# Other step orders for the head, the first main period and the six periods after it, in a decoder layer on eight cores

### Which function is being tuned?

```python
h = rms_norm(x, mix_pre_norm)                       # 1: token mixer
q_a, k_a, v_a, q_h, f_h, i_h, g_h = split(h @ w_in)
attn = sliding_window_sink_attention(q_a, k_a, v_a, sinks)   # window 128
rec = hgrn2_group(q_h, f_h, i_h, g_h, lower_bounds, out_norm) # linear recurrence
x = x + rms_norm(concatenate([attn, rec]) @ w_out, mix_post_norm)
h = rms_norm(x, ca_pre_norm)                        # 2: cross-attention, 256 memory tokens
x = x + rms_norm(memory_cross_attention(h, rms_norm(mem, mem_norm), wq, wk, wv, wo), ca_post_norm)
u = rms_norm(x, ffn_pre_norm) @ w_up                # 3: gated MLP, d_ff 2816
gate, val = split(causal_depthwise_conv(u, conv_w, width=3) + conv_b)
x = x + rms_norm((gelu(gate) * val) @ w_down, ffn_post_norm)
```

### Which lines change?

Three order tables exchanged.

The same steps stand in FIRST, SECOND and PERIOD, in another order; LAST, and all that a step does, stay. In PERIOD, XL+0 and XL+1 move ahead of the first up-projections, T1+0 comes after ten of these and not after seven, XL+2 and N1+2 stand behind T1+0, ROLL+ moves forward, and at the end T3+1 goes ahead of D-1.8 while N3+2 and N3+3 go behind D-1.10. In FIRST, KEEP (the store of the head's weights) moves forward, and the other steps by a few places.

```diff
 FIRST = """
-    PN.0.0 PN.0.1 PN.0.2 PT.0.0 PT.0.1 PT.0.2 PF.0.0 PF.0.1 PF.0.2 PF.0.3 PKV PI.0.0 PN.1.0 PN.1.1 PI.0.1 PI.0.2
-    KEEP PT.1.0 PK.0.0 PK.0.1 PT.1.1 PN.1.2 PN.1.3 PT.1.2 PT.1.3 PU.0.0 MN.0 MN.1 PF.1.0 PF.1.1 MT.0 PN.2.0
...
-    H4+3 ROLL+ XL.1.0 W+1.0 C2+1 W+1.1 N2+2 C3+0.0 N2+3 T2+2 C3+0.1 T2+3 XL.1.1 N3+0 C1+1.0 C1+1.1 C2+2 C2+3
-    C3+1.0 T3+0 N3+1 C3+1.1 XL.1.2 N3+2 T3+1 N3+3 T3+2 T3+3 XL.1.3
+    PN.0.0 PN.0.1 PN.0.2 PT.0.0 PT.0.1 PT.0.2 PF.0.0 KEEP PF.0.1 PI.0.0 PN.1.0 PF.0.2 PI.0.1 PF.0.3 PN.1.1
+    PN.1.2 PN.1.3 PKV PI.0.2 PK.0.0 PT.1.0 PT.1.1 PT.1.2 PT.1.3 MN.0 PI.1.0 MN.1 PF.1.0 PU.0.0 PI.1.1 PF.1.1
...
+    H3+3 H4+3 C2+0 W+1.0 C2+1 W+1.1 XL.1.0 N2+2 C3+0.0 T2+2 C3+0.1 N2+3 XL.1.1 T2+3 N3+0 C1+1.0 N3+1 T3+0 C1+1.1
+    C2+2 XL.1.2 C2+3 T3+1 C3+1.0 C3+1.1 XL.1.3 N3+2 N3+3 T3+2 T3+3 ROLL+
 """
...
 SECOND = """
-    U-0 N1+0 N1+1 U-22 U-1 U-23 VH-0 V-0 VH-22 V-22 U-2 VH-1 N1+2 U-24 VH-23 V-1 VH-2 T1+0 V-23 U-3 V-2 U-25
...
-    D-0.7 W+1.1 N2+2 D-0.8 N2+3 C3+0.0 D-0.9 D-0.10 DE-0.0 DE-0.1 DE-0.2 ROLL+ DE-0.3 T2+2 C3+0.1 D-1.0 D-1.1
-    T2+3 D-1.2 N3+0 C1+1.0 D-1.3 C1+1.1 D-1.4 C2+2 D-1.5 C2+3 C3+1.0 N3+1 D-1.6 C3+1.1 T3+0 D-1.7 N3+2 N3+3
-    D-1.8 D-1.9 T3+1 D-1.10 DE-1.0 DE-1.1 T3+2 DE-1.2 DE-1.3 FP- FX-0 FX-1 T3+3 FX-2 FX-3
+    N1+0 U-0 N1+1 U-22 VH-0 U-1 VH-22 V-0 U-23 VH-1 V-22 U-2 VH-23 V-1 VH-2 U-24 U-3 V-23 V-2 VH-24 N1+2 T1+0
...
+    T3+0 C1+1.0 D-1.2 D-1.3 C1+1.1 D-1.4 D-1.5 D-1.6 C2+2 C2+3 C3+1.0 D-1.7 C3+1.1 N3+1 D-1.8 N3+2 D-1.9 D-1.10
+    N3+3 DE-1.0 DE-1.1 DE-1.2 T3+1 DE-1.3 FP- FX-0 T3+2 FX-1 T3+3 FX-2 FX-3
 """
...
 PERIOD = """
-    COR- U-0 U-22 U-1 V-0 V-22 U-23 XL+0 V-1 XL+2 U-2 N1+0 U-24 U-3 V-23 XL+1 V-2 V-24 T1+0 N1+1 V-3 U-25 V-25
-    N1+2 U-4 XL+3 T1+1 U-26 N1+3 U-5 T1+2 V-4 U-27 G-2 T1+3 V-26 V-5 U-6 V-27 F+0 V-6 F+1 U-28 G-5 PRa+0 F+2 U-7
-    F+3 U-29 PRa+1 QH+0 QH+1 QH+2 QH+3 V-28 V-7 GH+0 U-8 PRb+0 PRb+1 U-30 V-29 GH+1 U-9 V-8 GH+2 GH+3 H1+0 IV+0
...
-    S1+2.1 G-14 U-39 H2+2 V-17 W+0.0 V-39 U-18 V-18 G-17 W+0.1 U-40 SD+2 U-19 S2+2 N2+0 HA+3 N2+1 U-41 V-40
-    S1+3.0 T2+0 U-20 V-19 V-41 S1+3.1 V-20 T2+1 H3+2 U-42 U-21 H4+2 V-42 SD+3 V-21 U-43 V-43 H1+3 C1+0.0 H2+3
-    D-0.0 D-0.1 D-0.2 C1+0.1 D-0.3 H3+3 D-0.4 C2+0 H4+3 G-20 D-0.5 C2+1 S2+3 ROLL+ D-0.6 W+1.0 G-21 D-0.7 W+1.1
-    D-0.8 N2+2 C3+0.0 N2+3 D-0.9 D-0.10 DE-0.0 DE-0.1 DE-0.2 DE-0.3 T2+2 C3+0.1 D-1.0 T2+3 D-1.1 C1+1.0 D-1.2
-    C1+1.1 D-1.3 D-1.4 C2+2 D-1.5 C2+3 N3+0 C3+1.0 N3+1 D-1.6 C3+1.1 T3+0 N3+2 D-1.7 D-1.8 D-1.9 N3+3 D-1.10
-    DE-1.0 DE-1.1 DE-1.2 DE-1.3 FP- T3+1 FX-0 T3+2 FX-1 T3+3 FX-2 FX-3
+    COR- XL+0 U-0 U-22 XL+1 U-1 U-23 U-2 V-0 V-22 V-1 N1+0 V-23 U-24 U-3 V-2 U-25 V-24 N1+1 V-3 U-4 V-25 U-26
+    XL+3 V-4 T1+0 XL+2 N1+2 U-5 T1+1 N1+3 U-27 T1+2 G-2 V-26 T1+3 V-5 U-6 U-28 V-27 F+0 F+1 PRa+0 F+2 V-6 F+3
+    U-7 PRa+1 QH+0 QH+1 V-28 U-29 V-7 QH+2 QH+3 GH+0 U-8 PRb+0 V-29 U-30 PRb+1 U-9 GH+1 GH+2 GH+3 G-5 HA+0 IV+0
...
+    T2+0 ROLL+ V-19 S1+3.0 V-41 U-42 S1+3.1 H3+2 V-20 T2+1 SD+3 U-21 V-42 H4+2 H1+3 V-21 U-43 V-43 H2+3 C1+0.0
+    D-0.0 D-0.1 C1+0.1 D-0.2 D-0.3 H3+3 S2+3 H4+3 C2+0 D-0.4 G-20 G-21 D-0.5 W+1.0 D-0.6 D-0.7 C2+1 W+1.1 N2+2
+    D-0.8 C3+0.0 N2+3 D-0.9 D-0.10 DE-0.0 DE-0.1 DE-0.2 T2+2 DE-0.3 C3+0.1 D-1.0 D-1.1 T2+3 N3+0 D-1.2 C1+1.0
+    T3+0 D-1.3 C1+1.1 D-1.4 D-1.5 C2+2 D-1.6 C2+3 N3+1 C3+1.0 D-1.7 C3+1.1 T3+1 D-1.8 D-1.9 D-1.10 N3+2 DE-1.0
+    DE-1.1 DE-1.2 DE-1.3 FP- FX-0 T3+2 N3+3 FX-1 T3+3 FX-2 FX-3
 """
```

More of the change, by code:

```diff
@@ L223 @@
 FIRST = """
-    PN.0.0 PN.0.1 PN.0.2 PT.0.0 PT.0.1 PT.0.2 PF.0.0 PF.0.1 PF.0.2 PF.0.3 PKV PI.0.0 PN.1.0 PN.1.1 PI.0.1 PI.0.2
-    KEEP PT.1.0 PK.0.0 PK.0.1 PT.1.1 PN.1.2 PN.1.3 PT.1.2 PT.1.3 PU.0.0 MN.0 MN.1 PF.1.0 PF.1.1 MT.0 PN.2.0
-    PU.0.1 PI.1.0 PI.1.1 PI.1.2 MT.1 PN.2.1 PF.1.2 PF.1.3 PN.2.2 PK.0.2 PI.1.3 PT.2.0 PN.2.3 CK.0 CK.1 CK.2
-    PT.2.1 PN.3.0 PI.2.0 CK.3 PT.2.2 PT.2.3 PN.3.1 CK.4 PU.0.2 PK.1.0 PK.1.1 CK.5 PN.3.2 PF.2.0 PF.2.1 PF.2.2
-    PI.2.1 PF.2.3 CK.6 PU.1.0 PI.2.2 PU.1.1 PK.1.2 PI.2.3 CK.7 PT.3.0 PK.1.3 PT.3.1 PT.3.2 PN.3.3 PI.3.0 CV.0
@@ L244 @@
-    C3+1.0 T3+0 N3+1 C3+1.1 XL.1.2 N3+2 T3+1 N3+3 T3+2 T3+3 XL.1.3
+    PN.0.0 PN.0.1 PN.0.2 PT.0.0 PT.0.1 PT.0.2 PF.0.0 KEEP PF.0.1 PI.0.0 PN.1.0 PF.0.2 PI.0.1 PF.0.3 PN.1.1
+    PN.1.2 PN.1.3 PKV PI.0.2 PK.0.0 PT.1.0 PT.1.1 PT.1.2 PT.1.3 MN.0 PI.1.0 MN.1 PF.1.0 PU.0.0 PI.1.1 PF.1.1
+    MT.0 PF.1.2 MT.1 PN.2.0 PN.2.1 PN.2.2 PF.1.3 PI.1.2 PI.1.3 CK.0 PK.0.1 PT.2.0 CK.1 PT.2.1 PT.2.2 PU.0.1
+    PN.2.3 PI.2.0 PI.2.1 PT.2.3 PN.3.0 CK.2 CK.3 PF.2.0 PK.0.2 PF.2.1 PF.2.2 PU.0.2 PF.2.3 CK.4 PN.3.1 PK.1.0
@@ new lines @@
+    CK.5 PI.2.2 PU.1.0 CK.6 PN.3.2 PI.2.3 PK.1.1 PT.3.0 CK.7 CV.0 PT.3.1 PU.1.1 PN.3.3 PN.4.0 CV.1 PT.3.2 PN.4.1
+    PI.3.0 PK.1.2 CV.2 PT.3.3 PI.3.1 PK.1.3 PU.1.2 PF.3.0 PK.2.0 PU.1.3 PF.3.1 PI.3.2 PK.2.1 PF.3.2 PF.3.3
+    PK.2.2 PN.4.2 PU.2.0 PI.3.3 PT.4.0 CV.3 PN.4.3 PU.2.1 PK.2.3 PI.4.0 PT.4.1 PT.4.2 PN.5.0 PN.5.1 PU.2.2
+    PI.4.1 PT.4.3 PU.2.3 PN.5.2 PK.3.0 PF.4.0 PF.4.1 PU.3.0 PF.4.2 PK.3.1 PI.4.2 PF.4.3 PI.4.3 PK.3.2 CV.4 CV.5
+    PT.5.0 PN.5.3 PU.3.1 CV.6 PK.3.3 PU.3.2 PT.5.1 PN.6.0 PI.5.0 PT.5.2 CV.7 PK.4.0 PU.3.3 PT.5.3 PN.6.1 PK.4.1
@@ new lines @@
+    PU.4.0 PF.5.0 PF.5.1 PK.4.2 PF.5.2 PF.5.3 PU.4.1 PN.6.2 PK.4.3 PI.5.1 PI.5.2 PI.5.3 PT.6.0 AF.0 PT.6.1
+    PT.6.2 PN.6.3 AF.1 PU.4.2 PT.6.3 PN.7.0 PU.4.3 PK.5.0 PF.6.0 PK.5.1 PF.6.1 PF.6.2 PF.6.3 PN.7.1 PN.7.2
+    PI.6.0 PI.6.1 PU.5.0 PI.6.2 PK.5.2 PN.7.3 PI.6.3 PU.5.1 PT.7.0 PU.5.2 AF.2 PT.7.1 PK.5.3 PI.7.0 PT.7.2
+    PU.5.3 PT.7.3 N1-0 AF.3 PI.7.1 N1+0 PK.6.0 PF.7.0 PF.7.1 PK.6.1 PF.7.2 PU.6.0 PF.7.3 PU.6.1 PK.6.2 N1+1
+    PI.7.2 BF.0 PK.6.3 PU.6.2 N1+2 PI.7.3 PU.6.3 PK.7.0 T1-0 BF.1 T1+0 T1+1 N1+3 PK.7.1 PU.7.0 T1+2 BF.2 PU.7.1
@@ new lines @@
+    T1+3 PK.7.2 F+0 F+1 PK.7.3 F+2 PU.7.2 F+3 QH+0 QH+1 QH+2 PU.7.3 QH+3 GH+0 GH+1 GH+2 GH+3 IV-0 PRa-0 IV+0
+    PRa-1 IV+1 IV+2 PRb-0 IV+3 YI Q+0 PRb-1 Q+1 Q+2 Q+3 PRa+0 K+ H1-0 S1-0.0 S1-0.1 SD-0 H2-0 S2-0 S1+0.0 PRa+1
+    S1+0.1 SD+0 HA-0 BF.3 H3-0 PRb+0 PRb+1 H1+0 H4-0 S2+0 H1+1 S1+1.0 H2+0 S1+1.1 W-0.0 SD+1 S1+2.0 S2+1 HA+0
+    W-0.1 H1+2 H2+1 H3+0 H1+3 H4+0 N2-0 S1+2.1 T2-0 HA+1 SD+2 H2+2 H3+1 H4+1 C1-0.0 H2+3 HA+2 S2+2 C1-0.1 W+0.0
+    C2-0 W+0.1 S1+3.0 N2+0 N2+1 C3-0.0 C3-0.1 T2+0 H3+2 H4+2 T2+1 N3-0 S1+3.1 SD+3 HA+3 C1+0.0 C1+0.1 T3-0 S2+3
@@ L245 @@
+    H3+3 H4+3 C2+0 W+1.0 C2+1 W+1.1 XL.1.0 N2+2 C3+0.0 T2+2 C3+0.1 N2+3 XL.1.1 T2+3 N3+0 C1+1.0 N3+1 T3+0 C1+1.1
+    C2+2 XL.1.2 C2+3 T3+1 C3+1.0 C3+1.1 XL.1.3 N3+2 N3+3 T3+2 T3+3 ROLL+
 """
 SECOND = """
-    U-0 N1+0 N1+1 U-22 U-1 U-23 VH-0 V-0 VH-22 V-22 U-2 VH-1 N1+2 U-24 VH-23 V-1 VH-2 T1+0 V-23 U-3 V-2 U-25
-    VH-24 U-4 VH-3 V-24 V-3 U-26 VH-25 N1+3 VH-4 G-2 T1+1 U-5 VH-26 U-27 V-25 V-4 V-26 T1+2 VH-5 V-5 U-6 VH-27
-    VH-6 T1+3 V-27 U-28 V-6 U-7 G-5 VH-28 F+0 VH-7 F+1 F+2 V-28 PRa+0 F+3 QH+0 U-29 U-8 VH-29 VH-8 QH+1 PRa+1
@@ L251 @@
[L251 to L255, removed]
@@ L256 @@
-    VH-39 W+0.0 SD+2 V-39 U-18 G-17 VH-18 S2+2 W+0.1 U-40 VH-40 V-18 S1+3.0 U-19 N2+0 U-41 VH-19 H2+3 V-40 VH-41
-    V-19 U-20 VH-20 H3+2 T2+0 V-41 U-42 V-20 N2+1 VH-42 V-42 U-21 H4+2 U-43 T2+1 VH-21 VH-43 V-21 V-43 C1+0.0
-    HA+3 D-0.0 D-0.1 G-20 D-0.2 S1+3.1 G-21 D-0.3 SD+3 C1+0.1 S2+3 D-0.4 H3+3 H4+3 D-0.5 D-0.6 C2+0 W+1.0 C2+1
-    D-0.7 W+1.1 N2+2 D-0.8 N2+3 C3+0.0 D-0.9 D-0.10 DE-0.0 DE-0.1 DE-0.2 ROLL+ DE-0.3 T2+2 C3+0.1 D-1.0 D-1.1
-    T2+3 D-1.2 N3+0 C1+1.0 D-1.3 C1+1.1 D-1.4 C2+2 D-1.5 C2+3 C3+1.0 N3+1 D-1.6 C3+1.1 T3+0 D-1.7 N3+2 N3+3
@@ L261 @@
-    D-1.8 D-1.9 T3+1 D-1.10 DE-1.0 DE-1.1 T3+2 DE-1.2 DE-1.3 FP- FX-0 FX-1 T3+3 FX-2 FX-3
+    N1+0 U-0 N1+1 U-22 VH-0 U-1 VH-22 V-0 U-23 VH-1 V-22 U-2 VH-23 V-1 VH-2 U-24 U-3 V-23 V-2 VH-24 N1+2 T1+0
+    VH-3 U-25 V-24 N1+3 T1+1 U-4 VH-25 V-3 U-26 V-25 VH-4 V-4 T1+2 T1+3 VH-26 V-26 G-2 U-5 F+0 F+1 F+2 VH-5 U-27
+    PRa+0 V-5 F+3 VH-27 QH+0 QH+1 QH+2 V-27 U-6 VH-6 PRb+0 QH+3 U-28 VH-28 V-6 U-7 U-29 V-28 VH-7 V-7 G-5 VH-29
+    GH+0 U-8 VH-8 V-29 GH+1 U-30 U-9 VH-30 PRa+1 V-8 GH+2 GH+3 VH-9 U-31 PRb+1 IV+0 V-30 IV+1 G-8 VH-31 IV+2
@@ new lines @@
+    IV+3 H1+0 Q+0 H1+1 U-10 VH-10 V-9 H2+0 U-32 V-31 VH-32 Q+1 U-11 H2+1 V-10 Q+2 Q+3 U-33 HA+0 HA+1 VH-11 V-32
+    V-11 VH-33 H1+2 U-12 V-33 VH-12 U-34 V-12 VH-34 H3+0 G-11 U-13 VH-13 H4+0 V-34 H3+1 H1+3 U-35 VH-35 K+ U-14
+    H4+1 U-36 V-13 VH-14 VH-36 V-35 S1+0.0 S1+0.1 H2+2 U-15 V-14 V-36 VH-15 SD+0 V-15 S2+0 S1+1.0 U-37 VH-37
+    V-37 S1+1.1 U-16 SD+1 H2+3 S2+1 S1+2.0 S1+2.1 W+0.0 VH-16 U-38 V-16 SD+2 U-17 VH-38 U-39 V-38 VH-17 VH-39
+    G-14 W+0.1 U-18 U-40 V-17 VH-18 V-39 G-17 U-19 VH-40 VH-19 V-18 N2+0 S1+3.0 U-41 V-40 S2+2 U-20 T2+0 VH-41
@@ new lines @@
+    HA+2 V-19 VH-20 V-41 S1+3.1 U-42 VH-42 SD+3 U-21 V-20 V-42 VH-21 V-21 H3+2 U-43 VH-43 V-43 HA+3 H4+2 D-0.0
+    D-0.1 G-20 S2+3 H3+3 ROLL+ N2+1 G-21 D-0.2 D-0.3 H4+3 D-0.4 D-0.5 T2+1 C1+0.0 D-0.6 D-0.7 W+1.0 C1+0.1 W+1.1
+    C2+0 N2+2 N2+3 D-0.8 D-0.9 C2+1 D-0.10 DE-0.0 DE-0.1 C3+0.0 DE-0.2 T2+2 C3+0.1 DE-0.3 D-1.0 N3+0 T2+3 D-1.1
+    T3+0 C1+1.0 D-1.2 D-1.3 C1+1.1 D-1.4 D-1.5 D-1.6 C2+2 C2+3 C3+1.0 D-1.7 C3+1.1 N3+1 D-1.8 N3+2 D-1.9 D-1.10
```

(16 more changed lines are left out.)

### What did one profiled run look like?

One profiled execution on the slowest core, in us unless ns is written; L12 is line 12 of the kernel. 1 busy time (PEld: TensorE's weight loads), 2 busy tenths in 40 slices (PEclk: granted clock), 3 DMA queues, 4 the chain that ended last, 5 costly groups with the idle time before them and its releaser, 6 DMA issues.

```text
span 2360.4 us, 34505 instructions; the slowest of 8 cores (2342.9 to 2360.4 us)
## 1 busy us (share of the span) xinstructions
PE 2076.0 (88%) x11478; PEld 980.2 (42%) x11478; DVE 1480.9 (63%) x2133; ACT 1385.2 (59%) x3183; POOL 430.6 (18%) x920
## 2 busy tenths in 40 slices
PE   4988887689877799989998999799989998999896
PEld 2544433244333344434443444344434443444442
DVE  4767165566634677577757675667566766676682
ACT  4677464466633576457745774478447844685461
POOL 1000000054320211021101220122102210131141
PEclk8999988799999899989999999899989998999998
DMA  9943575668677544654465546544654466455653
GB/s 210 233 117 99 117 188 182 175 148 173 152 179 193 178 143 150 202 171 143 141 200 188 148 136 202 183 143 130 204 193 138 135 189 199 127 152 182 191 152 107
DMA packets 198064, 389.02 MB, mean 165 GB/s; under 512 B 22274, under 2 KB 22530, under 8 KB 197892
## 3 DMA queue, kind: packets, MB, share of 16 engines
q1 hardware_dynamic: 174180, 336.31, 46.7%
q0 software_dynamic: 23712, 50.51, 11.1%
HBM read 374.32 MB, written 46.14 MB: 178 GB/s over the span
## 4 chain that ended last, share of the span: by engine, by line
PE 62%; DMA 12%; DVE 12%; ACT 9%; issue 3%; SPq 1%; POOL 1%; DVEq 0%; POOLq 0%; ACTq 0%
PE ubank L559 21%; PE fbank L559 15%; PE fbank L793 12%; PE ubank L846 9%; DMA wb<-t_ring 6%; ACT t_junk L875 3%; DMA t_X<-xm 2%; PE tbank L568 2%; DVE t_hr L1184 1%; DVE t_X L1361 1%; DMA t_aT<-wslots 1%; DMA t_ring<-wslots 1%; DVE t_cbuf L1427 1%; DVE t_cbuf L1424 1%; DMA t_ring<-wb 1%
## 5 line engine op out<-in xcount | busy, mean ns | idle before, releaser
L559 PE MATMUL ubank<-t_hTf,t_ring 128*128 128x512 bf16 (+1 forms) x2944 | 700.0, 390 | 24.1 <-DVE t_hTf L1172 11.4
L559 PEld LDWEIGHTS ubank<-t_hTf,t_ring 128*128 128x128 bf16 x2944 | 285.6, 101 | 370.4 <-issue 60.9
L1424 DVE SCALAR_TENSOR_TENSOR t_cbuf<-ubank,t_vecs,t_cbuf 128x511 f32<-128x511 f32 x352 | 262.0, 744 | 149.3 <-ACT t_uh L894 149.3
L894 ACT ACTIVATE t_cbuf<-ubank,t_vecs 128x512 f32<-128x512 f32 (+1 forms) x384 | 282.4, 753 | 105.6 <-POOL t_cor L1491 58.3
L846 PE MATMUL ubank<-t_ring,t_aT 128*128 128x512 bf16 x1408 | 324.2, 380 | 9.3 <-DMA t_ring<-wslots 5.9
L793 PE MATMUL fbank<-t_ring,t_hTc 128*128 128x512 bf16 x1056 | 252.6, 393 | 45.0 <-DVE t_hTc L1172 21.4
L1427 DVE SCALAR_TENSOR_TENSOR t_cbuf<-ubank,t_vecs,t_cbuf 128x510 f32<-128x510 f32 x352 | 263.4, 748 | 12.4
L559 PE MATMUL fbank<-t_hT,t_ring 128*128 128x512 bf16 x1088 | 249.2, 379 | 1.6 <-DMA t_ring<-wb 1.0
L1520 POOL TENSOR_TENSOR t_aT<-t_cbuf 128x512 bf16<-128x512 f32 x176 | 223.5, 1297 | 147.9 <-ACT t_cbuf L1136 147.9
L568 PE MATMUL tbank<-t_ident,t_hr 128*128 128x128 bf16 x1320 | 114.0, 236 | 122.6 <-DVE t_hr L1184 43.7
L1509 POOL TENSOR_TENSOR t_cbuf<-t_cbuf,t_cor 128x2 f32<-128x2 f32 x352 | 77.9, 223 | 760.7 <-DVE t_cbuf L1427 758.3
(11 more groups left out here) (202 smaller groups left out, 2747.3 us busy)
## 6 DMA issues: line engine op xcount, KB each, us to landing
t_ring<-wb SPq DMA_DIRECT2D x1026, 256.0 KB, 3.0
t_ring<-wslots POOLq DMA_DIRECT2D x118, 256.0 KB, 6.6
wb<-t_ring SPq DMA_DIRECT2D x86, 256.0 KB, 5.1
t_X<-xm SPq DMA_DIRECT2D x33, 512.0 KB, 5.1
out<-t_X POOLq DMA_DIRECT2D x32, 512.0 KB, 3.3
t_X<-xp SPq DMA_DIRECT2D x31, 512.0 KB, 14.2
wb<-t_cbuf SPq DMA_DIRECT2D x4, 1024.0 KB, 10.7
t_gain<-gains SPq DMA_DIRECT2D x6, 512.0 KB, 13.7
```

What stands on the lines that cost most here:

```text
L559: m = e.matmul(o, l, r, start=i == 0, stop=i == len(pairs) - 1)
L894: e.activation(out=o, in_=bank, func=func, **kw)._wait_ge(*W.due(mm, key)).then_inc(act.sem, act.up(done))
L1424: e.scalar_tensor_tensor(cc[:, 1:512], o[:, 0:511], vecs[:, V_CW + 44 + c:V_CW + 44 + c + 1], cc[:, 1:512], ALU.mult, ALU.add)._wait_ge(*W ...
```

### What were the times without the change?

| | us |
|---|---|
| time before, median of 3 | 2376.99 (2371.13 to 2621.8) |
| profiled execution: its own time | 2362.16 |
| its span on the slowest core | 2360.4 |
| TensorE busy in it | 2076.0 (88%) |
| VectorE / ScalarE / GpSimd busy | 1480.9 (63%) / 1385.2 (59%) / 430.6 (18%) |
| DMA, mean rate | 165 GB/s |

### Did it help?

The kernel now needs 1.9% more time.

The changed kernel took 2415.75 us (median), the kernel before 2374.06 us beside it: ratio 1.0188 (95% interval 1.0164 to 1.0211). That is slower, by about 2% (the interval does not tell on which side of it), and 3.75 us above the range that was given. The ratio is of the fast executions alone: one of the four of each kernel was slower as a whole (2621.8 us before, 2591.46 us after).

The account below looks back on a forecast made before the run. TensorE bounds a period's middle, with waits at the handover; six periods give -12 to +6 us, head and period 0 15 us either way, a sum near zero: 2376 us, range 2345 to 2412, within 2% at 0.78.

Parts of the forecast that it names:

- step 6: Head and period 0: reshuffled with no limit visibly removed, given 15 us either way.
- The 3.5 us wait at the first turn of a period will vanish: Start of a period: x loads issued several us earlier, ten up-projections ahead of the first turn, so its 3.49 us wait goes.
- Some 2 to 3 us come back at the turn of the third block (T1+2): Start of a period: third block's load directly ahead of its norm, 2 to 3 us new waiting; net gain 1 to 3 us.
- The forecast's own way to end slower: Third block's load waited for in full, about 5 us, end loses 3 us: six periods cost 48 us, 2425 us; slower 0.12.
- step 5: Middle of a period: bound by TensorE, which hardly waits there, so no order can gain much.
- The end of a period loses 1 to 2 us: End of a period: a 1.28 us norm tile on VectorE comes ahead of the last 0.69 us copy; loss 1 to 2 us.

### Why was the prediction wrong?

The forecast was no change, 2376 us; the change cost 1.9%, 2415.75 us against 2374.06. The main cause is where two loads of x stand: in the six repeated periods, XL+2, the load of the third block, now stands behind T1+0 (the turn of the first block), directly ahead of the norm that needs it, and XL+3, that of the fourth, leaves SyncE's queue with it. With XL+2 and XL+3 moved forward to XL+1 and nothing else altered, the changed kernel's ratio to before fell from 1.0188 (1.0164 to 1.0211) to 1.0010 (0.9973 to 1.0046), and periods 1 to 6 from 1475.6 to 1426.7 us, 20 us below the 1446.5 of before. So the late loads turned a gain of 20 us into a loss of 29. The wait is for the third block's load; no run parts it from XL+3. The head and period 0 lost 24 us more, for which no single cause was found (step 6).

1. *The 3.5 us wait at the first turn of a period will vanish.* Right. The first load goes out 0.3 us ahead of the first up-projection and not 9.4 us behind it, and T1+0 no longer waits.

2. *Some 2 to 3 us come back at the turn of the third block (T1+2), so the start of a period gains 1 to 3 us.* The right mechanism, and the term that was mis-sized most. The wait was 5.5 us. (The two terms, 3.5 us gone and 2 to 3 back, make 0.5 to 1.5 us and not the 1 to 3 that were stated.) The load left SyncE 20.5 us behind the first up-projection of the period, against 9.4 us before; it left at 1316.46 and its norm began on ScalarE at 1322.34; behind that stood the rest of the norm, the tile on VectorE and the copy of the turn before. At the start of a period the waits of TensorE that went (3.7, 0.4, 1.6 and 0.8 us, means of six periods on one core) and those that came (5.6 and 0.8) are nearly equal, so the start gained nothing. The forecast's own way to end slower had this load waited for in full, at about 5 us, as the unlikely case, though a row showed 5.1 us from issue to norm and only two up-projections stand between T1+0 and T1+2. Its price of 48 us for six periods left out the 3.5 us wait that goes in return; with that, 5 - 3.5 + 3 us in each of six periods is 27 us, close to the 29 measured, though the end lost 2 us and not 3, and the rest came in the middle (step 5).

3. *A wait costs its own length.* This was taken for granted, and the sum had no term for the clock. When the two loads were moved forward, a period became 8.2 us shorter, of which 5.2 us were idle time of TensorE and 2.9 us busy time of the same matmuls. With the late loads the 40 us around the wait were granted 0.91 of full speed, without them 1.00; in periods 1 to 6 TensorE spent 103 us at 1.2 GHz with the late loads and 51 us without (medians of six cores). In the trace the clock fell at 1325.1 us, late in the 5.5 us (1320.4 to 1325.9) in which TensorE did nothing. By the Trainium skill, page "TensorE: Matmul & The Clock Gate", section "What's actually happening", the lower clock is the default and activity lifts it. The fall in the trace agrees with the second; that the lower level is the default, no run here shows. Against the kernel before, the clock explains little of the loss: there TensorE spent 80 us at 1.2 GHz, and of the 29 us that periods 1 to 6 lost, 25 are idle time and 4 busier matmuls.

4. *The end of a period loses 1 to 2 us, because a norm tile stands between the last updates of x.* The size was about right: the waits from the last down-projection to the next first up-projection went from 3.0, 1.2 and 1.0 us to 0.7, 5.4 and 1.0, 1.9 us more. The reason given is shown only in part. With this placement alone in the kernel before, the wait ahead of the last turn did grow, from 1.2 to 5.95 us, and the 3.0 us ahead of the turn before it went. But with the changed table's end put back into the order of before, the wait ahead of the last turn fell to 0.79 us, and 5.20 us appeared ahead of the turn before it; that kernel took 1.0125 (1.0081 to 1.0169) times the time of before, and 1.0140 (1.0097 to 1.0184) with the end as changed. So something else in the changed order holds the end as long. A step that is left is that the last output matmuls of the cross-attention now have three down-projections behind them and not four (5.34 us for 24 matmuls against 7.07 for 32), so that the last blocks' norms begin closer to the end. That is argued from the two timelines, not shown by a run.

5. *The middle is bound by TensorE, which hardly waits there; no order can gain much in it.* True as said, but the sum put the middle at nothing, and there it failed in a small way that repeats. The waits in the middle grew from 2.7 to 4.4 us a period, 10 us in six periods, a third of what these lost. Waits of 0.4 to 0.7 us came in at two up-projections, a score step, a recurrence step and the first down-projection, a turn's grew from 0.4 to 0.6 us, and 1.3 us at a cross-attention step went. That TensorE hardly waited there bounds what a new order can gain, not what it can lose.

6. *The head and period 0: 15 us either way, no limit visibly removed.* This step failed too. They lost together, the head 6.6 us (ratio 1.0028, 1.0013 to 1.0044, with its table changed alone) and period 0 17.5 us (1.0074, 1.0053 to 1.0095, alone), 24 us in one direction. In the head all of it is idle time of TensorE (119.9 to 127.9 us, medians of six cores). In period 0, on the slowest core of each run, the waits for weights at its matmuls shrank, from 35.6 to 22.0 us, but others came: the granted clock over it fell from 0.94 to 0.90 and the same matmuls were busy 9 us longer (6 us in the medians), and from the last down-projection to the next period's first up-projection 10.6 us went by and not 7.2. With its second half alone in the changed order, period 0 took 311.4 us, between the 303.4 before and the 320 with the whole table; that kernel's ratio to before, 1.0006 (0.9970 to 1.0042), shows no loss by itself. Which step in its first half costs the other half stays open, and so does the cause of the head's 7 us.

### What carries over to other kernels?

In a kernel whose engines walk one list in order, a load must stand in that list at least its own time, plus all that lies behind it to its reader, ahead of that reader: here 5.9 us from issue to norm and 3.6 more to the matmul, 9.5 us, which is more than five up-projections of 1.73 us, and only two stood there. Ask of each moved load, not only of the ones that move forward, what now stands between it and its use. Where TensorE hardly waits, a new order can still lose. Price a wait of the matmul engine by what it does to the clock too: taking one of 5.5 us away was worth 8.2 us.
